# Two modulation batches moved from TensorE to VectorE at the start of a two-block transformer kernel

### Which function is being tuned?

```python
c_act = jax.nn.silu(c)
mod = c_act @ ada_w[layer] + ada_b[layer]            # 1024 x 6144
sh1, sc1, g1, sh2, sc2, g2 = jnp.split(mod, 6, axis=-1)
h = modulate(rms_norm(x, norm_g[layer, 0]), sh1, sc1)
z = jax.nn.gelu(h @ w_in); u, v = jnp.split(z, 2, axis=-1)
v = layer_norm(v, ln_g, ln_b)
mixed = jnp.einsum('gts,bcsgd->bctgd', w, v) + b_s.T[:, :, None]
y = (u * mixed.reshape(B, T, SGU_WIDTH)) @ w_out
x = x + g1[:, None, :] * rms_norm(y, norm_g[layer, 1])
h = modulate(rms_norm(x, norm_g[layer, 2]), sh2, sc2)
y = jnp.square(jax.nn.relu(h @ ff_w_in[layer])) @ ff_w_out[layer]
```

### Which lines change?

G0A and S0B leave the list of batches that TensorE multiplies. VectorE multiplies and accumulates their 12 chunks, and TensorE sums the partitions of the accumulators once for each. The loads of S0B move: two before the third U chunk, two before the fourth, two before the first output chunk and two before the second, where four stood before the first output chunk and two before each of the next two. The sum of G0A stands behind the third U chunk and its columns behind the fourth; ScalarE copies its rows after the gelu of the third U chunk. The sum of S0B stands ahead of the last output chunk.

```diff
--- before.py
+++ after.py
@@ -93,7 +93,7 @@
     CHUNKS = [4 if b in GATES else 8 for b in range(13)]
     FIRST = [sum(CHUNKS[:b]) for b in range(14)]
 
-    PE_BATCHES = (S0, G0A, S0B, S2, G2B)
+    PE_BATCHES = (S0, S2, G2B)
 
     def on_pe(b):
         return b in PE_BATCHES
@@ -127,7 +127,7 @@
         for j in range(12):
             if j == 1:
                 ada_loads(4)
-            ada_loads([0, 0, 1, 1, 1, 1, 0, 0, 4, 2, 2, 0][j])
+            ada_loads([0, 0, 1, 1, 1, 1, 2, 2, 2, 2, 0, 0][j])
             if j < 4:
                 M_V.append(pl.m(cols(I["a_w_in"][0], 1024 + 256 * j)))
             elif j < 8:
@@ -702,7 +702,7 @@
                     if j == 0:
                         act.wait_ge(s_lv, 1)
                         act.activation(lr[:, 1, :], lr[:, 0, :], ACT.Sqrt).then_inc(s_lr, 1)
-                    if j == 1:
+                    if j == 2:
                         ada_row(G0A)
                 splits(M_AO[3] + 1)
                 use_roots()
@@ -1809,8 +1809,6 @@
             ada_cols(S0)
             if has("gmlp"):
                 for j in range(4):
-                    if j >= 2:
-                        ada_chunks(1)
                     linear_mid(M_V[j], hh, hl, tm=True, o=0 if j == 0 else None)
                     if j == 0:
                         pe.wait_ge(s_vrow, 16 * 13)
@@ -1822,11 +1820,10 @@
                         mm = pe.transpose(ps[b][:, q * P:q * P + P], ws[:, 4 * b + q, :], ident[:, :])
                     mm.then_inc(s_wsT, 1)
                 for j in range(4):
-                    if j < 2:
-                        ada_chunks(1)
                     linear_mid(M_U[j], hh, hl)
                     if j == 2:
-                        ada_cols(G0A)
+                        ada_sum(G0A)
+                ada_cols(G0A)
 
                 def mix(b):
                     for g in (2 * b, 2 * b + 1):
@@ -1835,7 +1832,6 @@
                             mm = pe.matmul(ps[4 + b % 3][:, c0:c0 + P], v_tm[:, tt, g * P:g * P + P], wT[:, g, :], start=True, stop=True)
                     mm.then_inc(s_mix, 1)
 
-                ada_chunks(2)
                 pe.wait_ge(s_wT, 1)
                 pe.wait_ge(s_vn, 2)
                 pe.wait_ge(s_mid, pl.um[M_U[3]] + 1)
@@ -1851,9 +1846,8 @@
                     if j == 3:
                         gain_row(U_GMLP, 0)
                         gain_row(U_GMLP, 1)
+                        ada_sum(S0B)
                     rows_onto_y(M_AO[j], *h_rows(2 * j), last=j == 3).then_inc(s_mm, 1)
-                    if j < 2:
-                        ada_chunks(2)
                 ada_cols(S0B)
                 chunks[0] = FIRST[S1]
             if has("ffn0"):
```

### What did one profiled run look like?

How to read it: one execution, slowest core, us unless ns; L and a number is a source line. 1 busy time by engine, 2 the same in 40 slices (tenths; PEclk the granted TensorE clock), 3 DMA queues, 4 the chain that set the end, 5 groups by cost and what they waited for, 6 DMA issues and landing times.

```text
span 1154.6 us, 17610 instructions
## 1 busy us (share of the span) xinstructions
PE 1080.5 (94%) x7291; PEld 940.1 (81%) x7291; DVE 790.9 (68%) x1170; ACT 530.8 (46%) x692; POOL 46.4 (4%) x77
## 2 busy tenths in 40 slices
PE   4998899999998978989899999999998999999997
PEld 1786598889878977778688788979988769999996
DVE  0457588769877863673685477955368679888896
ACT  2342544344455433572635425444464546454443
POOL 0000000000000000000000000030026000000000
PEclk8999999999999986987999999999999999999999
DMA  9895769888965972013294779943422364645600
GB/s 370 307 378 209 276 214 368 313 315 284 336 219 175 335 263 74 2 37 110 82 369 169 257 285 400 383 152 110 131 89 93 127 216 150 205 161 183 218 38 36
DMA packets 129786, 243.57 MB, mean 211 GB/s; under 512 B 6360, under 2 KB 101163, under 8 KB 122539
## 3 DMA queue, kind: packets, MB, share of 16 engines
q1 hardware_dynamic: 125184, 238.76, 58.6%
q10 hardware_dynamic: 4523, 3.70, 1.2%
HBM read 239.30 MB, written 1.05 MB: 208 GB/s over the span
## 4 chain that ended last, share of the span: by engine, by line
PE 73%; DVE 14%; ACT 4%; DMA 4%; issue 3%; SPq 1%; POOL 0%; ACTq 0%; DVEq 0%
PE bank L1740 21%; PE bank L1665 10%; PE bank L1666 10%; PE bank L1667 10%; DVE wlo L1023 3%; PE bank L1641 2%; ACT whi L607 2%; DMA raw<-in_ada_w_dram 2%; PE bank L1595 2%; PE bank L1677 1%; DVE x L1125 1%; PE bank L1679 1%; PE bank L1678 1%; PE bank L1928 1%; DMA raw<-in_a_w_in_dram 1%
## 5 line engine op out<-in xcount | busy, mean ns | idle before, releaser
L1023 DVE TENSOR_TENSOR wlo<-raw,whi 128x2048 fp32r<-128x2048 f32 x145 | 329.2, 2275 | 136.6 <-ACT whi L607 135.7
L607 ACT ACTIVATE whi<-raw 128x2048 fp32r<-128x2048 f32 x145 | 274.6, 1896 | 178.7 <-PE bank L1740 63.1
L1665 PE MATMUL bank<-hcat,whi 128*128 128x256 f32 x1096 | 315.9, 288 | 4.8 <-DVE wlo L1023 4.8
L1666 PE MATMUL bank<-hcat,whi 128*128 128x256 f32 x1096 | 312.3, 285 | 0.0
L1667 PE MATMUL bank<-hcat,wlo 128*128 128x256 f32 x1096 | 312.2, 285 | 0.0
L1665 PEld LDWEIGHTS bank<-hcat,whi 128*128 128x128 f32 x1096 | 212.6, 194 | 14.7 <-issue 6.4
L1666 PEld LDWEIGHTS bank<-hcat,whi 128*128 128x128 f32 x1096 | 212.7, 194 | 1.3
L1667 PEld LDWEIGHTS bank<-hcat,wlo 128*128 128x128 f32 x1096 | 212.6, 194 | 0.0
L1553 DVE SCALAR_TENSOR_TENSOR cvt<-ut,vec,cvt 128x189 f32<-128x189 f32 (+2 forms) x176 | 68.2, 429 | 22.7 <-ACT cvt L990 20.3
L1740 PE MATMUL bank<-whi,fhi 128*128 128x512 f32 x240 | 76.9, 402 | 0.0
L1740 PE MATMUL bank<-wlo,fhi 128*128 128x512 f32 x240 | 75.5, 396 | 0.0
(11 more groups left out here) (380 smaller groups left out, 1779.9 us busy)
## 6 DMA issues: line engine op xcount, KB each, us to landing
raw<-in_ada_w_dram SPq DMA_DIRECT2D x48, 1024.0 KB, 7.6
raw<-in_ff_w_in_dram SPq DMA_DIRECT2D x32, 1024.0 KB, 7.1
raw<-in_ff_w_out_dram SPq DMA_DIRECT2D x32, 1024.0 KB, 7.1
raw<-in_w_ada_dram SPq DMA_DIRECT2D x24, 1024.0 KB, 8.9
raw<-in_w_up_dram SPq DMA_DIRECT2D x22, 1024.0 KB, 5.2
raw<-in_w_in_dram SPq DMA_DIRECT2D x12, 1024.0 KB, 8.0
raw<-in_w_down_dram SPq DMA_DIRECT2D x11, 1024.0 KB, 5.0
raw<-in_a_w_in_dram SPq DMA_DIRECT2D x8, 1024.0 KB, 13.2
```

The costliest lines, as they stand in the source:

```text
L607: act.activation(whi[:, m % SPL, 0:w], raw[:, pl.nm[m] % RAW, 0:w], ACT.Copy).then_inc(s_hi, 1)
L1023: dve.tensor_tensor(wlo[:, m % SPL, 0:w], raw[:, pl.nm[m] % RAW, 0:w], whi[:, m % SPL, 0:w], ALU.subtract).then_inc(s_lo, 1)
L1665: pe.matmul(dst, wh[:, kt, n], ah[:, kt, :], start=kt == 0, stop=False)
L1666: pe.matmul(dst, wh[:, kt, n], al[:, kt, :], start=False, stop=False)
```

### How long did it take before?

| what | value |
|---|---|
| median of 3 runs | 1157.71 us (1156.3 to 1157.73) |
| profiled execution, its own time | 1156.65 us |
| its span | 1154.6 us |
| TensorE matmul busy | 1080.5 us, 94% |
| VectorE busy | 790.9 us, 68% |
| ScalarE busy | 530.8 us, 46% |
| granted TensorE clock, mean | 0.961 of full speed |
| DMA | 243.57 MB, 211 GB/s over the span |

### Did it help?

The kernel now needs 1.4% more time.

| | before | after |
|---|---|---|
| median | 1157.01 us (4 runs) | 1172.97 us (1172.15 to 1173.79, 4 runs) |
| ratio to before | | 1.0139, 95% interval 1.0122 to 1.0157 |
| span of the profiled execution | 1154.6 us | 1170.4 us |
| TensorE matmul busy | 1080.5 us | 1074.0 us |
| VectorE busy | 790.9 us | 819.3 us |

The change costs 16 us. TensorE has 6.5 us less to do, VectorE 28.4 us more.

What follows compares the result with a forecast made beforehand. Loads were taken to set the pace up to about 84 us, then VectorE. Delays of 8, 4.7 and 4.7 us, less 2 to 3 us given back, were summed to +14 us: 1171 us, range 1163 to 1178.

Steps and rivals of the forecast that it cites:

- Which load is late, and the work behind it: Fourth U chunk lands near 84 us behind 4 MB more, low part ready near 88; gate's modulation starts 8 us later.
- The two pairs of chunks: On VectorE, two chunks ahead of the first output split cost 4.7 us, two ahead of the second another 4.7 us.
- The gate's four chunks in idle time: On VectorE, the four chunks of the first gate fall into idle time while loads arrive.
- The failed step: 2 to 3 us given back: ScalarE's two splits and stage copy, which delayed the squares, now lie ahead of the products and return 2 to 3 us.
- TensorE's saving: Twelve chunks leave TensorE, about 1 us each in the chain of waits, some in idle time: perhaps 6 us leave it.

### Why the prediction held, and the step of it that failed

**The main cause.** The change cost 16 us because it put the eight chunks of the second shift and scale ahead of work that everything else waited for. VectorE worked without a pause from 97.8 to 130.5 us and set the pace there, and four of the chunks stood in this run itself, a pair of 4.8 us ahead of the split of the first output chunk and a pair ahead of the second. With all seven multiply-adds of that batch cut to one column, loads and waits unchanged, the kernel took 1164.28 us instead of 1172.97: 8.7 of the 16 us are this arithmetic. The rest, 7 to 8 us (1164.28 against 1156.53 for the kernel before beside it), came with the order around it. The loads of the first four chunks put the third and fourth U chunk back, the statistics of V for the layer norm follow the split of the fourth on VectorE, and the gate's modulation began at 97.79 us instead of 90.55. With the old order of loads and both batches on VectorE the low part of the fourth U chunk was back at 77.63 us and the statistics at 79.84. That this accounts for all of the 7 to 8 us is read from the timelines; no run takes the late loads away without putting more chunks ahead of the first output split.

**Which load is late, and the work behind it.** The prediction had the fourth U chunk land near 84 us and its low part ready near 88, from 4 MB more ahead of it. ScalarE began to split it at 83.02, as soon as it had landed, and the low part was written from 85.78 to 88.06. The gate's modulation was forecast for 98.5 and began at 97.79. This step held.

**The two pairs of chunks.** 4.7 us each were forecast, from 2.34 us a chunk. The starts of the splits behind them moved from +7.2 to +12.0 and to +16.7 us, 4.7 each. This step held. The price goes with the chunks and not with their loads: with the loads back in their old order and both batches on VectorE the gate's modulation came 3.4 us sooner, but four chunks (8.55 us) then stood ahead of the first output split instead of two, and the kernel took 1172.95 us. The Trainium skill, "VectorE: DVE Perf Modes", section on the perf-mode tier table, puts a float32 `tensor_scalar` of 2048 elements in the 2× tier (1227 ns) and a `tensor_tensor` in 1× (2293 ns). The trace agrees for both: the first multiply of a sum (`tensor_scalar`) took 1.28 us and each low-part subtraction (`tensor_tensor`) 2.28 us. The multiply-add is a third kind of instruction; it reads two tensors as the subtraction does, and took 2.36 us.

**The gate's four chunks in idle time.** They were taken as free, and they are: with the gate's batch alone on VectorE, and TensorE making the gate's columns ahead of the fourth U chunk as before, the kernel took 1156.94 us against 1156.86. The prediction did not see that the change also put those columns behind the fourth U chunk. With that order kept and only the gate's batch moved, the kernel took 1160.80 us: the gate's modulation began 3.0 us late, and TensorE, idle for 6.56 us ahead of the mixing matmuls, then took 5.46 us for 24 of them instead of 2.92. In the changed kernel itself this order did not bind, because ScalarE copied the rows at 96.05 us, when TensorE had been done with that U chunk for 2 us. That was luck, as the prediction had not weighed it. It bound as soon as the rows came sooner: with V's statistics taken ahead of the split of the fourth U chunk, the rows were copied at 93.54, but TensorE's products of that chunk lasted until 99.8, the modulation began at 100.68 and the kernel took 1173.36 us.

**The failed step: 2 to 3 us given back.** The prediction said that ScalarE's two weight splits and its copy of the rows of the second shift and scale would lie ahead of the last products and no longer delay the squares. They did not move: in ScalarE's program they follow the copies of the gain rows, which wait for TensorE behind the third output chunk. ScalarE's timeline before and then after:

```profile
129.02 0.60 ACT L625 ACTIVATE gain<-bank 128x512 f32<-128x512 f32 x1 [0.26 <-PE bank L1629]
129.51 3.71 ACT L607 ACTIVATE whi<-raw 128x2048 fp32r<-128x2048 f32 x2
133.12 0.58 ACT L619 ACTIVATE stage<-bank 128x512 f32<-128x512 f32 x1
133.59 0.60 ACT L647 ACTIVATE t<-bank 128x512 f32<-128x512 f32 x1
```

```profile
145.97 0.60 ACT L625 ACTIVATE gain<-bank 128x512 f32<-128x512 f32 x1 [0.26 <-PE bank L1629]
146.46 3.71 ACT L607 ACTIVATE whi<-raw 128x2048 fp32r<-128x2048 f32 x2
150.07 0.58 ACT L619 ACTIVATE stage<-bank 128x512 f32<-128x512 f32 x1
150.55 0.59 ACT L647 ACTIVATE t<-bank 128x512 f32<-128x512 f32 x1
```

The squares (L647) wait for the same 3.71 us of splits as before. So nothing came back: the squares began at 150.55 instead of 133.59 us, +17, where the prediction had +14 (its own terms, 8 and twice 4.7 less 2 to 3, add up to 14.4 to 15.4). The time was 1173.0 instead of 1171, inside the range. The spans of the two traces differ by 1 us less than this. No run explains that, and the kernel before varies by more than 1 us from one execution to the next (1155.71 to 1157.73 us).

**What became of TensorE's saving.** The prediction let perhaps 6 us of TensorE's work leave the chain of waits, but put nothing of it into its sum. In the chain of waits of before, two chunks of the second shift and scale (1.85 us) stood between the second and the third output chunk:

```profile
113.98 5.72 PE bank L1740 x24
119.70 1.85 PE bank L1595 x16
121.56 5.71 PE bank L1740 x24
```

Those are gone, and the lower clock took them back. Before, the two output chunks took 5.72 and 5.71 us at the full 2.4 GHz; after, 13.54 together. TensorE had been idle from 98 to 106.6 us and from 125.5 to 130.7, and its granted clock was 0.60 from 131 to 137 us, a mix of the full level and half of it, 1.2 GHz. With zero matmuls in those idle stretches the two took 11.15 us. The Trainium skill, "TensorE: Matmul & The Clock Gate", Part 1, says that an idle TensorE falls to half its clock and returns to the full one under load; the trace agrees, with 0.51 granted in the idle stretch from 98 to 106.6 us and 1.00 under load from 140 us on. The price was 2.4 us of 16 by the traces; the times do not confirm it, for the kernel with the zero matmuls took 1172.49 us against 1172.97, with intervals that overlap.

**Why TensorE's chunks had been cheap.** A TensorE chunk is 8 matmul records of 642 ns, and the group of them took 1.06 us in the timeline, against 2.36 us for the same chunk on VectorE. The Trainium skill, "TensorE: Matmul & The Clock Gate", Part 3, says that matmuls whose outputs start at different groups of 32 PSUM partitions run at the same time. This kernel writes the four column groups so, and the overlap in the trace agrees.

### What carries over to other kernels?

Before work is moved to an engine with a lower share of busy time (68% against 94% here), look at that engine in the stage where the work lands: VectorE had worked without a pause from 90.55 to 113.8 us, and taking 6.5 us of busy time off TensorE put 9.4 us of multiply-adds on the path and some 7 us of late loads beside them. An in-order engine pays for work where it stands in its program, so four gate chunks between arriving loads cost nothing (1156.94 us against 1156.86), while the arithmetic of the second shift and scale in an unbroken run cost 8.7 us. When a small step between two engines is moved along with the work, as the gate's columns were, time it by itself: with the gate alone on VectorE its place was worth 4 us (1160.80 against 1156.94), though it cost nothing in the changed kernel, where the rows came later.

### What did the runs show that was not expected?

- Two orders held the gate together. Taking V's statistics 7 us earlier had its rows copied 2.5 us sooner and its modulation begun 2.9 us later, because the statistics stood ahead of the fourth U chunk's split and the columns behind that chunk's products. The products themselves took 8.0 us instead of 6.0, as TensorE had been idle for 4.43 us before them and ran at a granted clock of 0.50 for their first 4.4 us.
- TensorE lost its full clock in the gaps of a stage in which it was the waiting engine: the mean was 0.59 in 100 to 120 us, against 1.00 before. The mixing matmuls there ran at half speed without moving the end, since VectorE was still at its multiply-adds. Only the second and third output chunk in the next stretch paid, 2.4 us by the traces. With the gate alone on VectorE the same slow mixing did move the end, for there TensorE had more to do behind it.
